# Scaled rounding of the memory on ScalarE, and the first chunk's products in the common order

**Profiler page.** How to read it: one execution, slowest core, us unless ns; L and a number is a source line. 1 busy time by engine, 2 the same in 40 slices (tenths; PEclk the granted TensorE clock), 3 DMA queues, 4 the chain that set the end, 5 groups by cost and what they waited for, 6 DMA issues and landing times. The chain is left out here.

```text
span 372.0 us, 6199 instructions
## 1 busy us (share of the span) xinstructions
PE 363.9 (98%) x2406; PEld 339.7 (91%) x2406; DVE 292.2 (79%) x394; ACT 222.5 (60%) x403; POOL 158.9 (43%) x114
## 2 busy tenths in 40 slices
PE   8999999899999999999999999999999999999994
PEld 8999889799899899899999998999998889988883
DVE  4998899836478587565847999797399999869986
ACT  6986874786437427527859923964849218470522
POOL 1021799268838627933485063502551773000000
PEclk9999999999999999999999999999999999999998
DMA  7998135331320342415610101613305014030263
GB/s 284 396 399 288 60 102 127 117 111 58 113 59 0 115 120 74 157 57 173 180 56 3 56 0 59 224 59 114 115 1 169 2 60 167 3 116 0 101 210 146
DMA packets 21181, 43.28 MB, mean 116 GB/s; under 512 B 4600, under 2 KB 8992, under 8 KB 20896
## 3 DMA queue, kind: packets, MB, share of 16 engines
q1 hardware_dynamic: 21008, 42.81, 33.9%
q10 hardware_dynamic: 144, 0.08, 0.1%
HBM read 38.01 MB, written 4.87 MB: 115 GB/s over the span
## 5 line engine op out<-in xcount | busy, mean ns | idle before, releaser
L580 PE MATMUL ps<-x_hi,w_hi 128*128 128x344 f32 x258 | 83.4, 323 | 0.0
L580 PE MATMUL ps<-x_hi,w_lo 128*128 128x344 f32 x258 | 82.4, 319 | 0.0
L580 PE MATMUL ps<-x_lo,w_hi 128*128 128x344 f32 x258 | 82.4, 319 | 0.0
L580 PEld LDWEIGHTS ps<-x_hi,w_hi 128*128 128x128 f32 x258 | 48.5, 188 | 0.6 <-issue 0.4
L1489 POOL TENSOR_TENSOR w_lo<-w_stage,w_hi 128x1024 fp32r<-128x1024 f32 x9 | 23.6, 2623 | 58.9 <-ACT w_hi L1048 45.0
L580 PEld LDWEIGHTS ps<-x_lo,w_hi 128*128 128x128 f32 x258 | 48.5, 188 | 0.2
L580 PEld LDWEIGHTS ps<-x_hi,w_lo 128*128 128x128 f32 x258 | 48.5, 188 | 0.0
L703 PE MATMUL ps<-x_hi,w_hi 128*128 128x258 f32 x128 | 36.8, 287 | 0.0
L703 PE MATMUL ps<-x_lo,w_hi 128*128 128x258 f32 x128 | 36.3, 283 | 0.0
L703 PE MATMUL ps<-x_hi,w_lo 128*128 128x258 f32 x128 | 36.3, 283 | 0.0
L703 PEld LDWEIGHTS ps<-x_hi,w_hi 128*128 128x128 f32 x128 | 24.3, 190 | 0.0
(11 more groups left out here) (394 smaller groups left out, 1117.9 us busy)
## 6 DMA issues: line engine op xcount, KB each, us to landing
w_stage<-in_w_tiles SPq DMA_DIRECT2D x9, 512.0 KB, 3.7
mixT<-in_xT SPq DMA_DIRECT2D x8, 516.0 KB, 8.4
w_stage<-in_w_tiles SPq DMA_DIRECT2D x16, 256.0 KB, 3.6
x_ring<-in_x_all SPq DMA_DIRECT2D x6, 512.0 KB, 4.4
o_y<-zT SPq DMA_DIRECT2D x5, 512.0 KB, 2.9
zT<-in_w_mem SPq DMA_DIRECT2D x4, 512.0 KB, 12.1
cache<-in_kc SPq DMA_DIRECT2D x8, 256.0 KB, 3.1
cache<-in_vcT SPq DMA_DIRECT2D x8, 256.0 KB, 3.5
```

The costliest lines, as they stand in the source:

```text
L580: last = pe.matmul(ps[:, bank, 0:GN], w[:, slot, wk], xx[:, k, cols], start=(x == 0 and n == 0), stop=(x == KT - 1 and n == 2))
```

**Starting point.**

| what | value |
|---|---|
| time, median of 3 runs (lowest to highest) | 373.71 us (373.65 to 373.83) |
| the profiled execution's own time, and its span | 373.8 us, 372.0 us |
| mean granted TensorE clock | 0.995 |
| TensorE busy | 363.9 us, 98% of the span |
| VectorE busy | 292.2 us, 79% |
| ScalarE busy | 222.5 us, 60% |
| GpSimd busy | 158.9 us, 43% |
| all waits of TensorE with a releaser, us | 1.1 (a constant at the start), and in stage 0: 0.6, 0.5, 0.3, 0.2 |

**Reference program.**

```python
def mem_kv(mem, g_mem, w_mk, w_mv):              # 256 memory tokens, 1024 wide
    m = rmsnorm(mem, g_mem)
    return (m @ w_mk), (m @ w_mv)                # keys and values, 4 heads x 64

def mixer_layer(x, mk, mv, ...):                 # x: 1024 prompt rows, then 8 sample rows
    z = rmsnorm(x, g_pre) @ w_in                 # 2432 columns: u, v, ga, xb, gb, q, gc
    ...
    out_c = cross_attend(q, mk, mv) * silu(gc)   # softmax over the 256 tokens
    o = concat([out_a, out_b, out_c]) @ w_out
    return x + rmsnorm(o, g_post)
```

**Modification.** ScalarE rounds the memory with the learned factor as the activation's scale, one row block at a time, as soon as the memory has arrived; VectorE's multiplication before it goes, and its low halves are one operation that multiplies and subtracts. Stage 0 takes the order of all the others, 1 to 8, and its transposes come after the first part of the seventh product. The sums T1 and T4 change places in the list; the low halves of T3, T2 and T1 go ahead of the third evacuation of tile 3 on VectorE.

```diff
-FIRST_ORDER = (1, 4, 2, 3, 6, 5, 7, 8)
...
-        T3, T2, T4, T1 = range(4)
+        T3, T2, T1, T4 = range(4)
...
     (TensorE, stage 0: seventh product)
-                    if s == 0:
-                        turn()
                     pe.wait_ge(kept_done, 3 * s + 3)
                     block(bx, W3, xb, False)
-                    if s > 0:
-                        turn()
+                    turn()
                     plain(bx, 0, b).then_inc(pr_done, 1)
...
-                if s == 0:
-                    fourth()
-                    second()
-                    third()
-                    sixth()
-                    fifth()
-                else:
-                    second()
-                    third()
-                    fourth()
-                    fifth()
-                    sixth()
+                second()
+                third()
+                fourth()
+                fifth()
+                sixth()
                 seventh()
...
     (ScalarE, memory)
-                act.wait_ge(memg_done, i + 1)
-                act.activation(memT_hi[:, kk, :], memT[:, kk, :], ACT.Copy).then_inc(mhi_done, 1)
+                act.wait_ge(memT_in[i], 16)
+                act.activation(memT_hi[:, 2 * i, :], memT[:, 2 * i, :], ACT.Copy, scale=pc("g_mem", 2 * i))
+                act.activation(memT_hi[:, 2 * i + 1, :], memT[:, 2 * i + 1, :], ACT.Copy,
+                               scale=pc("g_mem", 2 * i + 1)).then_inc(mhi_done, 1)
...
     (ScalarE, sums)
             t_highs_x(T3)
             t_highs_x(T2)
+            t_highs_x(T1)
+            t_highs_x(T4)
             plain_highs(0, (0,))
-            t_highs_x(T4)
...
                 if s == 0:
                     plain_highs(0, (1,))
-                    t_highs_x(T1)
...
     (VectorE, memory)
-                kk = slice(2 * i, 2 * i + 2)
-                dve.wait_ge(memT_in[i], 16)
-                dve.tensor_tensor(memT[:, kk, :], memT[:, kk, :],
-                                  pc("g_mem", 2 * i, 2).unsqueeze(2).broadcast_to([P, 2, NM]), ALU.mult).then_inc(memg_done, 1)
                 dve.wait_ge(mhi_done, 2 * i + 1)
-                dve.tensor_tensor(memT_lo[:, kk, :], memT[:, kk, :], memT_hi[:, kk, :].bitcast(F),
-                                  ALU.subtract).then_inc(mlo_done, 1)
+                for k in (2 * i, 2 * i + 1):
+                    last = dve.scalar_tensor_tensor(memT_lo[:, k, :], memT[:, k, :], pc("g_mem", k),
+                                                    memT_hi[:, k, :].bitcast(F), ALU.mult, ALU.subtract)
+                last.then_inc(mlo_done, 1)
...
     (VectorE, sums)
             dve.tensor_tensor(t_raw_x[T4], t_raw_x[T4], t_raw_x[T2], ALU.subtract).then_inc(tsum_done, 1)
+            t_low(T3)
+            t_low(T2)
+            t_low(T1)
             evac(3, 2, mixT[:, 7, grp(2)])
...
     (VectorE, stage 0)
-                if s == 0:
-                    t_low(T3)
-                    t_low(T2)
-                    t_low(T4)
-                dve.wait_ge(pr_done, nth(s, 2))
+                dve.wait_ge(pr_done, BLOCKS * s + 2)
                 dve.tensor_copy(two[:, b], bz).then_inc(kept_done, 1)
-                dve.wait_ge(pr_done, nth(s, 3))
+                dve.wait_ge(pr_done, BLOCKS * s + 3)
                 dve.tensor_copy(two[:, a], by).then_inc(kept_done, 1)
                 if s == 0:
-                    t_low(T1)
+                    t_low(T4)
```

More of the change, by code:

```diff
@@ L282, in by_k @@
             return t.rearrange("p (k n) -> p k n", k=2)
-        T3, T2, T4, T1 = range(4)
-        t_raw_x = [by_k(t) for t in (mixT[:, 0, :], t_sums[:, TT:2 * TT], zT[:, 10, :], zT[:, 9, :])]
-        t_high_x = [by_k(t) for t in (mixT_r[:, 1, :], t_sums_r[:, 0:TT], x_r[:, TT:2 * TT], x_r[:, 0:TT])]
-        t_low_x = [by_k(t) for t in (mixT_r[:, 0, :], t_sums_r[:, TT:2 * TT], z_r[:, 2 * TT:3 * TT], z_r[:, TT:2 * TT])]
+        T3, T2, T1, T4 = range(4)
+        t_raw_x = [by_k(t) for t in (mixT[:, 0, :], t_sums[:, TT:2 * TT], zT[:, 9, :], zT[:, 10, :])]
+        t_high_x = [by_k(t) for t in (mixT_r[:, 1, :], t_sums_r[:, 0:TT], x_r[:, 0:TT], x_r[:, TT:2 * TT])]
+        t_low_x = [by_k(t) for t in (mixT_r[:, 0, :], t_sums_r[:, TT:2 * TT], z_r[:, TT:2 * TT], z_r[:, 2 * TT:3 * TT])]
         x_11 = by_k(x_ring[:, 0, :])
@@ L304, in banks @@
             return ((0, 2, 1), (1, 0, 2), (2, 1, 0))[s % 3]
-        def nth(s, b):
-            return BLOCKS * s + (FIRST_ORDER.index(b) + 1 if s == 0 else b)
         def gn(m):
@@ L342, in build @@
             "const_set", "wlo_done", "xsq_done", "whi_done", "xhi_done"))
-        xlo_done, memg_done, root_done, xsum_done, rstdB_done = map(sem, (
-            "xlo_done", "memg_done", "root_done", "xsum_done", "rstdB_done"))
+        xlo_done, root_done, xsum_done, rstdB_done = map(sem, (
+            "xlo_done", "root_done", "xsum_done", "rstdB_done"))
         kvp_done, kv_done = map(sem, ("kvp_done", "kv_done"))
@@ L772, in fifth @@
                     if s == 0:
-                        pe.wait_ge(xlo_done, KT - XG + 4)
+                        pe.wait_ge(xlo_done, KT - XG + 3)
                     block(by, W5, sums(T1), False).then_inc(pr_done, 1)
@@ L779, in sixth @@
                     if s == 0:
-                        pe.wait_ge(xlo_done, KT - XG + 3)
+                        pe.wait_ge(xlo_done, KT - XG + 4)
                     block(bz, W4, sums(T4), False)
@@ L1813, in attend @@
                     sample_max()
-                if s == 0:
-                    t_low(T3)
-                    t_low(T2)
-                    t_low(T4)
-                dve.wait_ge(pr_done, nth(s, 2))
+                dve.wait_ge(pr_done, BLOCKS * s + 2)
                 dve.tensor_copy(two[:, b], bz).then_inc(kept_done, 1)
-                dve.wait_ge(pr_done, nth(s, 3))
+                dve.wait_ge(pr_done, BLOCKS * s + 3)
                 dve.tensor_copy(two[:, a], by).then_inc(kept_done, 1)
                 if s == 0:
-                    t_low(T1)
+                    t_low(T4)
                 dve.wait_ge(p_done, s * 4 + 4)
                 dve.reciprocal(rsum[:, :], sums[:, :]).then_inc(rsum_done, 1)
-                dve.wait_ge(pr_done, nth(s, 4))
+                dve.wait_ge(pr_done, BLOCKS * s + 4)
                 dve.tensor_tensor(one[:, a], bx, rstdB[:, a], ALU.mult).then_inc(ev_done, 1)
@@ L1829, in attend @@
                     sample_norm()
-                dve.wait_ge(pr_done, nth(s, 5))
+                dve.wait_ge(pr_done, BLOCKS * s + 5)
                 dve.wait_ge(ev_done, 4 * s + 1)
@@ L1834, in attend @@
                     op()
-                dve.wait_ge(pr_done, nth(s, 6))
+                dve.wait_ge(pr_done, BLOCKS * s + 6)
                 dve.wait_ge(kept_done, 3 * s + 2)
```

**Predicted.** TensorE, busy 98% of the span, was taken as the bound; 1.4 us of idle time in place of 1.59 gave a gain of 0.2 us, so 373.5 us, with a range of 372.6 to 374.6 us.

**Outcome.** New time over old: 1.0036, so close to no change.

The changed kernel takes 375.36 us (median of 8 executions, 373.96 to 375.68) against 373.68 us before: a ratio of 1.0036, with a 95% interval of 1.0026 to 1.0046. It is slower by 0.36%, where a gain of 0.2 us was forecast.

What follows compares the result with a forecast made beforehand.

Steps and rivals of the forecast that it cites:

- Where the change acts: TensorE around stage 0: matmuls unchanged, so the change can only move its idle time, 1.59 us between 60 and 80 us.
- When the chain starts: VectorE in stage 0: its chain to the seed runs from the end of tile 3's second group, about 60.6 us.
- the memory part is slack: Memory rounding: four multiplications leave VectorE, TensorE does not wait for the memory's halves; no direct gain, no backlog at the sums.
- The length of the chain: VectorE, second to third evacuation of tile 3: 7.3 us, to 67.9 us; ScalarE's seed of 0.37 makes it 68.3.
- the second product: TensorE in stage 0: starts after the scores at 66.15 us, takes an estimated 0.75 us, ends at 66.9 us.
- What idle time costs: TensorE in stage 0: 1.4 us of idle time in place of 1.59, a gain of 0.2 us.
- The strongest way to the other side: GpSimd's subtractions stretch VectorE's five chain operations by 0.3 us or more each; seed wait 3 us, 375.1 us; slower by over 0.2%: 0.17.

Runs made afterwards that it cites:

- the one of 4.5 us: Changed kernel with one more VectorE operation of 1032 columns ahead of tile 3's third evacuation: median 378.37 us, ratio 1.0128.

**Why the prediction was wrong.**

The main cause of the measured slowdown is the third evacuation's place behind three low halves on VectorE. It gathers TensorE's idle time into one wait of 2.2 us for the seed, and behind that wait the granted clock falls from 2.4 to 1.2 GHz in most executions, which costs about 1.3 us: of 18 executions four lie near 374.1 us, twelve near 375.4 us and two above. Two numbers show it. With 14 idle transposes put into that wait, and the next product beginning no earlier, the median went from 375.45 to 374.01 us, and the executions at 375.4 us were gone. With that evacuation alone put back ahead of the low halves, the median was 374.11 us and no execution of ten was above 374.67 us, although TensorE's idle time was larger in sum.

*Where the change acts: right.* The prediction put the whole effect into TensorE's idle time at the start of stage 0, and into the new chain second evacuation, T2, T4, three low halves, third evacuation, seed. The profile after has that wait, for that reason, and no other long one in the stage.

*When the chain starts: wrong.* The prediction took it from the end of tile 3's second group, at 60.6 us, as if VectorE stood ready. VectorE began at 61.85 us, 1.25 us later. Part of that was in the trace before, where it began at 61.08 us with T1 just done. The rest came from the change. In the memory stage, two operations of 256 columns had taken the place of one of 512; beside GpSimd's subtractions they took up to 2.62 us each instead of 0.48 us, 4.49 us for the two where the one had taken 2.12 us. So VectorE left the memory stage at 47.82 instead of 46.47 us, and 0.77 us of this delay remained at the second evacuation. The step that failed here is the sentence that the memory part is slack and lets VectorE reach the sums without a backlog.

*The length of the chain: nearly right.* The sum was 7.3 us; it took 6.97 us. For T4 the prediction had 1.34 us; it had taken 1.58 us in the trace before, and without a GpSimd operation beside it now took 1.23 us. Most of the difference is that each operation starts some 0.08 us before the record of the one ahead of it ends, which a sum of durations leaves out. The seed ended 1 us later than forecast and the second product 0.3 us later, so that the wait came to 2.2 us and not to 1.4 us.

*What idle time costs: wrong, and this made the outcome.* The sum counted 1.4 us of idle time against 1.59 us, one for one, as though one wait and four short ones were the same, and put the clock at nothing. By idle time alone the change costs 0.3 to 0.6 us: the four executions without the loss lie at 374.0 to 374.3 us, and in the trace of one of them stage 0 took, from its first product to that of the next stage, 15.62 us instead of 15.31 us. The rest is the clock.

No trace of an execution near 375.4 us was taken, so in the changed kernel the fall is inferred. It is borne out by the run with the transposes, and by the mean clock, on average lower by 0.0044 in the executions near 375.4 us. The fall itself is seen where the wait was longer. With the memory part undone the wait was 3.2 us, the granted clock read 0.50 behind it, and matmuls started 0.215 us apart instead of 0.12 us for 3.4 us, a loss of 1.5 us. The Trainium skill's page "TensorE: Matmul & The Clock Gate", in Part 1, says that TensorE's clock is gated down when it has not been busy, on a schedule that does not begin with the kernel. The first the traces here show; the second would explain why the same wait brings the loss in 14 of 18 executions and not in all, and no run here shows it.

Nor is a microsecond of idle time always the same without the clock. The idle times of the two traces differ by 0.79 us, but stage 0 by 0.31 us, because each interruption costs more than its idle time. Around the wait of 0.6 us in the trace before, two matmuls start 0.90 us apart where 0.12 us is usual, a loss of 0.78 us. The kernel before had four such interruptions, the changed one has two.

*The strongest way to the other side.* It named GpSimd's subtractions stretching VectorE's chain, with a wait of 3 us and 375.1 us. The time was near, but by luck: in the traced executions GpSimd stretched next to nothing in that chain (T2 took 1.35 us), by a narrow margin, the last low half starting at 67.17 us and GpSimd's operation at 67.23 us. With the memory part undone the named stretching did come, and a wait of 3.2 us; that took 377.03 us, since the fall of the clock, which the prediction did not name, came on top.

*The two parts do not add.* The kernel before with the memory part of the change alone took 373.93 us, the changed kernel with that part undone 377.03 us, and both parts together 375.4 us. In the changed kernel GpSimd, too, comes early out of the memory stage, and it is through with stage 0's small weight blocks at 62.53 us, where it takes until 65.30 us with the memory part undone. In that run it therefore stood beside T4 (1.59 us instead of 1.23) and the first low half (1.76 us instead of 1.23); and the last low half, set back by them, came behind GpSimd's next operation (2.28 us instead of 1.23). The memory part delays VectorE at the sums by 0.6 us against that run, and still spares the new order a wait of 1 us.

Open is what the two executions at 376.72 and 377.41 us have on top. If GpSimd's operation wins by the 0.06 us that it loses by in the trace, the wait grows by about 1 us; that would fit, and was not seen.

**What to carry to other kernels.**

Idle time of a tensor engine that is otherwise busy is not one sum. Here 2.84 us of it in pieces of up to 1.5 us left the median at 374.1 us, while 2.38 us, with one piece of 2.2 us, mostly cost the clock as well and made it 375.4 us. Before gathering short waits into one, look for what the wait ends on, and give that (here an evacuation of 0.5 us) an early place on its engine; if that can't be done, work of no use in the gap kept the clock up here. Where the times of one kernel lie in two groups, compare the mean granted clock of the groups, averaged over many executions, before looking for a cause in the one that was traced. A single mean can mislead, because the end of the kernel moves it by as much as a fall does.

**What the runs showed of the hardware that was not expected.**

A wait of 2.2 us was enough for a loss in 14 of 18 executions that filling the wait removed; that it is a fall of the granted clock was seen in traces with waits of 3.2 and 4.5 us. With a longest wait of 1.5 us, ten executions showed no such loss. The clock fell 0.3 us after the wait of 3.2 us had ended, but well before the end of the one of 4.5 us. The fall behind the wait of 3.2 us cost 1.5 us in matmuls that started 0.215 us apart instead of 0.12 us.

VectorE's multiply-and-subtract of 256 columns, 0.48 us alone, took up to 2.62 us beside GpSimd. A tensor operation of 1032 columns on VectorE took 1.23 us when it started 0.06 us ahead of GpSimd's, and 2.28 us when it started behind, so the order of two starts that lie hundredths of a microsecond apart can decide a whole one.
